# Feed-forward on tokens turned without their reciprocal root: the root multiplies the gate sums and the SiLU on GpSimd

## The chip, the cores and the metric

One Trainium2 chip, one of its cores. The metric is the device time in microseconds (us) of one execution; three runs of the kernel before gave 1812.40, 1813.27 and 1813.19 us, median 1813.19.

Engine names as in the profile: PE is TensorE (its weight loads are the row PEld), DVE is VectorE, ACT is ScalarE, POOL is GpSimd, SP is the engine that issues the weight DMAs.

## The reference, cut to what matters

256 tokens of width 1024 pass through two layers of the first block, then one layer of a second block with a 16-expert mixture. The change touches only the feed-forward of the two first layers:

```python
hn = rms_norm(h, norm_ffn[i])             # h * rsqrt(mean(h*h) + 1e-6) * gain
gu = hn @ w_gate_up[i]                    # 1024 -> 2 * 2816
h = h + (silu(gu[..., :D_FF]) * gu[..., D_FF:]) @ w_down[i]
```

With r the reciprocal root of a token (one number per token), hn @ W equals r * ((h * gain) @ W). So silu(gate) * up is silu(r * G) * r * U, where G and U are the products of the tokens that were not multiplied by r.

## The kernel before

All of it is one program with an instruction order written out by hand for each engine; the engines meet through semaphores (`wait_ge`, `then_inc`). There is no planner: what stands first in an engine's list is done first.

**Split products.** Matrix products keep f32 accuracy by splitting each operand into a high part (rounded to the fp32r type) and a low rest. The weights come in units of 128x2048 values, one DMA each, into a ring of six slots. ACT writes the high part of a unit (`high`, its copy is L853), DVE subtracts it from the unit and so writes the low part (`low`, L2204), and the PE needs both (`w_split`). `high(n)` may start when the buffer pair is free, which is when the unit two before it has been used (`w_used`).

**The head of a feed-forward.** The last unit of the output projection (`lay_last`) leaves four sums in PSUM. DVE adds them to the tokens `h` one by one (`add_piece`, L2321, semaphore `wo_add`), pieces 0 and 1 being the first 128 tokens. ACT squares each piece and sums the squares; from them come the mean (DVE), the root (ACT) and its reciprocal (DVE). Then half of each token tile is multiplied by the reciprocal on DVE (`scaled`) and half on ACT (`scaled_rest`) into `tok`. The PE turns `tok` by 16 transposes (`turn_scaled`, L1419), with matmuls on zeros between them (`keep_busy`, L1391). ACT evacuates the turned chunks times the gain as `xH` (`evac_norm`, L917), DVE the rests as `xL` (L2249), eight chunks of 128x256 each. The first matmul of the feed-forward (L1730) needs the first chunk of both.

**The steps of a feed-forward.** The 2816 hidden columns are eleven steps of 256. Step c uses three units: gate, up and down, numbered f0, f0+1 for step 1, and then gate, up of step c and down of step c-1: f0+2, f0+3, f0+4, and so on. The PE does gate(c), up(c), down(c-1) in turn; steps 2 to 9 are a loop of four rounds with two steps each. Around it:

- DVE (`gated`): sums the gate product of two PSUM banks into `s_sb` (L2538), `low(n + 2)`, sums the up product, waits for the SiLU, multiplies the two (L2553), `low(n + 3)`, and writes the low part of the product (L2557).
- ACT (`silu`, `hidden_high`): `high(n + 2)` as soon as the gate product is done, SiLU of the gate sums in place (L1061), `high(n + 3)`, later the high part of the product (L1066).
- In step 11 the DVE does `low(n + 3)` ahead of the multiplication, and that unit is the last down unit; its high part stands on ACT behind the SiLU. The high part of unit n + 2 was written before the step began, because that unit has buffers of its own. The last down products (`last_downs`) then need the low part of the last down unit and the low part of step 11's product (`hid_ok`).

GpSimd does nothing in a feed-forward before the change. Its list is: biases of layer 0's attention, biases of layer 1's attention (the first four of them while layer 0 still runs), later work of the second block.

Of the kernel before, what the change touches and what calls it, by code (L numbers as in the profile page):

```python
# [24 lines left out]
ALU = mybir.AluOpType  # L25
# [3 lines left out]
P = 128  # L29
# [35 lines left out]
def build(nc, x, mem, norm_mix, norm_mem, norm_ffn, norm_final, w_in_fox, b_fgate, w_in_moba,  # L65
# [4 lines left out]
    with ctx:  # L70
# [109 lines left out]
        oH = view(0, KD, S, split=True)  # L180
        pT = tok[:, :, :].rearrange("p b (h k q) -> p b h k q", h=2, k=NT)
# [217 lines left out]

        def dif_bias(n):  # L400

            return 2 * LAY_ADDS["bias"] + n
# [5 lines left out]
        sg_ok = [sem(f"sg_ok{L}") for L in range(2)]  # L408
# [354 lines left out]


# [74 lines left out]
        def _(act):  # L839
# [118 lines left out]
            for L in range(2):  # L958
# [84 lines left out]
                name = f"ffn{L}"  # L1043
                for i in range(2 * NT):
                    act.wait_ge(wo_add[L], i + 1)
                    square(h, i, i, scratch(i)).then_inc(nrm["sq"], 1)
                    if i % 2 == 1:
                        root(name, i // 2, i)
                        scaled_rest(name, h, tok, i // 2)
                evac_norm(name, ROW[name], 2)  # L1050
                high(wout_u[L][-1] + 2)
# [4 lines left out]
                def silu(n, par, c, i=None):  # L1056

                    product(n, i)
                    act.wait_ge(hid_f[L], hid_at(c, "gate") if i is None else i * 6 + hid_at(c, "gate"))
                    two = s_sb[:, 2 * par:2 * par + 2, :]  # L1060
                    act.activation(two, two, ACT.Silu).then_inc(sg_ok[L], 1)  # L1061
                    high(n + 3, i)
# [317 lines left out]
        def _(pe):  # L1380
# [29 lines left out]
            def turn_scaled(name, src, first):  # L1410

                for t in range(NT):
                    keep_busy((1, 7)[t], 0)
                    for b in range(4):
                        if b % 2 == 0:
                            pe.wait_ge(nrm[("diag", "rest")[b // 2]], norm_at(name, ("diag", "rest")[b // 2], t + 1))
                        for j in range(2):
                            k = 2 * b + j
                            mm = pe.transpose(b2(first + b)[:, j, P * t:P * t + P], src[:, t, P * k:P * k + P], ident[:, :])  # L1419
                        if t == NT - 1:  # L1420
                            mm.then_inc(nrm["tr"], 1)
                keep_busy(4, 0)
# [245 lines left out]
            for L in range(2):  # L1668
# [47 lines left out]
                turn_scaled(name, tok, 2)  # L1716
# [5 lines left out]
                def wide_unit(n, first, i=None):  # L1722

                    pe.wait_ge(w_split, n + 1 if i is None else i * RING + (n + 1))
                    for j in range(2):
                        for k in range(KD):
# [5 lines left out]
                            if k > 0:  # L1732
                                mm = pe.matmul(b2(first + j), wh, xHL[:, :, k, :], start=False, stop=k == KD - 1)  # L1733
                    mm.then_inc(w_used, 1)

                def gate_up(n, c, i=None):
# [57 lines left out]
                for b in range(4, 8):  # L1794
# [402 lines left out]
        def _(dve):  # L2197
# [134 lines left out]
            def added_roots(name, n, done, split):  # L2332

                add_piece(0, n, done)
                low_quarter(split, 0)
                add_piece(1, n, done)
                mean(name, 0)
                low_quarter(split, 1)
                add_piece(2, n, done)
                scaled(name, h, tok, 0)  # L2340
                add_piece(3, n, done)
                low_quarter(split, 2)
                mean(name, 1)
                scaled(name, h, tok, 1)
                low_quarter(split, 3)
# [129 lines left out]
            for L in range(2):  # L2475
# [65 lines left out]
                def gated(n, par, c, i=None):  # L2541

                    gate, up = (a[:, 2 * par:2 * par + 2, :] for a in (s_sb, p_sb))
                    summed(gate, 0, n, i)
                    low(n + 2, i)
                    if c < FFN_STEPS:
# [5 lines left out]
                    dve.wait_ge(sg_ok[L], c if i is None else i * 2 + c)  # L2552
# [447 lines left out]
```

## Time and profile before

| | |
|---|---|
| median of three runs | 1813.19 us (1812.40 to 1813.27) |
| span of the profiled execution | 1811.3 us |
| PE busy | 1438.4 us, 79% |
| DVE busy | 686.9 us, 38% |
| ACT busy | 532.6 us, 29% |
| POOL busy | 117.0 us, 6% |
| feed-forward of layer 0 | about 161 to 344 us |
| feed-forward of layer 1 | about 458 to 641 us |
| expert stage | from about 903 us to the end |

The profile shows one execution; its span of 1811.3 us is 1.9 us under the median of the timed runs. A row of a timeline says when a group of equal instructions started (us from the span's start), how long the group took, its engine, line, operation, tiles and shapes, their number, and in square brackets how long the engine had been idle just before and what released it. Neighbouring instructions of one engine overlap by some 0.1 us in these rows, so an engine that never waits shows starts that lie closer than the durations. "128x512 f32" is a tile of 128 partitions with 512 f32 values each.

### The profile page before, as it was taken

The numbers are of one execution on the slowest core, as the hardware profiler recorded it, in microseconds if no ns is written. First come the engines' busy times: TensorE is split into PE (matmuls) and PEld (weight loads), VectorE is DVE, ScalarE is ACT, GpSimd is POOL, SyncE is SP. The second block draws the span as 40 slices with busy tenths as digits, with TensorE's granted clock in tenths as the row PEclk, the third lists the DMA queues.
The fourth block names the chain that finished last, engine by engine and source line by source line (L and its number), as shares of the span: only waits on it lengthen the run. The fifth ranks groups of instructions, "written<-read, shape, count | busy, mean of one in ns | idle before, by whom it ended". The sixth has DMA issues, their size and how long they took to land.

```text
span 1811.3 us, 21347 instructions
## 1 busy us (share of the span) xinstructions
PE 1438.4 (79%) x8756; PEld 875.9 (48%) x8756; DVE 686.9 (38%) x1175; ACT 532.6 (29%) x873; POOL 117.0 (6%) x146
## 2 busy tenths in 40 slices
PE   7999999999999999999986656565565565566655
PEld 7887888887888889778631111111111111111111
DVE  5677666666666667887610000000000000000000
ACT  6545444645544476566510000000000000000000
POOL 0161000012000011042200000000000000000000
PEclk9999999999999999999998887887888778877788
DMA  8534555543455544425899999999999999999997
GB/s 266 179 136 136 187 187 186 168 156 119 163 187 191 191 162 141 140 95 187 336 418 428 428 427 428 428 428 428 428 428 427 427 428 428 428 428 428 428 428 333
DMA packets 130679, 541.83 MB, mean 299 GB/s; under 512 B 10157, under 2 KB 86146, under 8 KB 106146
## 3 DMA queue, kind: packets, MB, share of 16 engines
q1 hardware_dynamic: 130376, 540.46, 75.6%
q8 instruction: 61, 1.00, 0.2%
q0 software_dynamic: 48, 0.13, 0.0%
q14 instruction: 24, 0.20, 0.0%
q10 hardware_dynamic: 170, 0.04, 0.0%
HBM read 539.56 MB, written 1.05 MB: 298 GB/s over the span
## 4 chain that ended last, share of the span: by engine, by line
DMA 45%; PE 9%; DVE 2%; ACT 1%; issue 1%; SPq 0%; DVEq 0%; ACTq 0%
DMA ew<-in_expert_w_gate_dram 15%; DMA ew<-in_expert_w_down_dram 15%; DMA ew<-in_expert_w_up_dram 14%; PE bank L2130 3%; PE bank L1384 1%; PE bank L2170 1%; PE bank L1385 1%; PE bank L1386 1%; PE bank L2002 1%; DVE wHL L2204 1%; SPq L674 0%; PE bank L2108 0%; PE bank L2031 0%; DVE wHL L2810 0%; DVE nmax L2741 0%
## 5 line engine op out<-in xcount | busy, mean ns | idle before, releaser
L2130 PE MATMUL bank<-ew,xeT 128*32 128x512 f32 x2048 | 321.1, 760 | 222.4 <-DMA ew<-in_expert_w_up_dram 124.8
L2204 DVE TENSOR_TENSOR wHL<-ring,wHL 128x2048 fp32r<-128x2048 f32 (+1 forms) x119 | 272.2, 2289 | 105.6 <-ACT wHL L853 105.1
L853 ACT ACTIVATE wHL<-ring 128x2048 fp32r<-128x2048 f32 (+1 forms) x124 | 236.6, 1908 | 238.4 <-PE bank L1733 132.2
L2130 PEld LDWEIGHTS bank<-ew,xeT 128*32 128x32 f32 x2048 | 62.5, 125 | 473.1 <-DMA ew<-in_expert_w_up_dram 204.9
L2170 PE MATMUL bank<-ew,tok 128*32 128x512 f32 x960 | 156.2, 784 | 102.9 <-DMA ew<-in_expert_w_down_dram 96.7
L1733 PE MATMUL bank<-xHL,wHL 128*128 128x512 f32 x588 | 210.0, 396 | 0.0
L2965 DVE TENSOR_TENSOR tok<-tok,bank 128x512 f32<-128x512 f32 x16 | 11.0, 687 | 505.1 <-PE bank L2130 505.1
L1731 PE MATMUL bank<-xHL,wHL 128*128 128x256 f32 x672 | 174.1, 279 | 0.0
L2971 DVE TENSOR_TENSOR h<-h,bank 128x512 f32<-128x512 f32 x60 | 37.5, 682 | 307.2 <-PE bank L2184 307.2
L2170 PEld LDWEIGHTS bank<-ew,tok 128*32 128x32 f32 x960 | 30.3, 127 | 212.5 <-DMA ew<-in_expert_w_down_dram 142.3
L1731 PEld LDWEIGHTS bank<-xHL,wHL 128*128 128x128 f32 x672 | 126.6, 188 | 8.2
L1733 PEld LDWEIGHTS bank<-xHL,wHL 128*128 128x128 f32 x588 | 110.4, 188 | 22.1
L1384 PE MATMUL bank<-xHL,wHL 128*128 128x256 f32 x384 | 113.1, 295 | 0.6 <-DVE wHL L2204 0.4
L1385 PE MATMUL bank<-xHL,wHL 128*128 128x256 f32 x384 | 108.5, 282 | 0.0
L1386 PE MATMUL bank<-xHL,wHL 128*128 128x256 f32 x384 | 108.4, 282 | 0.0
L1364 ACT ACTIVATE tok<-bank 128x512 f32<-128x512 f32 x16 | 9.6, 597 | 279.2 <-PE bank L2130 279.2
L1366 ACT ACTIVATE gate_hi<-bank 128x256 f32<-128x256 f32 x16 | 6.1, 384 | 289.8 <-PE bank L2145 289.8
L1371 ACT ACTIVATE tok<-bank 128x512 f32<-128x512 f32 (+1 forms) x16 | 9.3, 584 | 267.5 <-PE bank L2170 250.6
L1386 PE MATMUL bank<-wHL,hidL 128*128 128x512 f32 (+1 forms) x224 | 86.4, 386 | 0.0
L1384 PEld LDWEIGHTS bank<-xHL,wHL 128*128 128x128 f32 x384 | 73.2, 191 | 9.1 <-issue 5.8
L1384 PE MATMUL bank<-wHL,hidH 128*128 128x512 f32 (+1 forms) x192 | 74.3, 387 | 0.3 <-DVE wHL L2204 0.3
L1385 PE MATMUL bank<-wHL,hidH 128*128 128x512 f32 (+1 forms) x192 | 73.8, 385 | 0.0
(378 smaller groups left out, 2164.9 us busy)
## 6 DMA issues: line engine op xcount, KB each, us to landing
ew<-in_expert_w_gate_dram SPq DMA_DIRECT2D x64, 2048.0 KB, 45.9
ew<-in_expert_w_up_dram SPq DMA_DIRECT2D x64, 2048.0 KB, 46.2
ew<-in_expert_w_down_dram SPq DMA_DIRECT2D x62, 2048.0 KB, 46.3
ring<-in_w_gate_up_dram SPq DMA_DIRECT2D x44, 1024.0 KB, 5.0
ring<-in_w_down_dram SPq DMA_DIRECT2D x22, 1024.0 KB, 4.8
ring<-in_w_in_dram SPq DMA_DIRECT2D x22, 1024.0 KB, 5.0
ring<-in_w_out_dram SPq DMA_DIRECT2D x12, 1024.0 KB, 4.8
ring<-in_w_in_fox_dram SPq DMA_DIRECT2D x10, 1024.0 KB, 9.2
```

The lines of the kernel that those rows point to most:

```text
L853: act.activation(split_part(n, 0, 0, w.stop), ring[:, slot(n), w], ACT.Copy).then_inc(w_hi, 1)
L1384: pe.matmul(out, lh, rh, start=start, stop=False)
L1385: pe.matmul(out, lh, rl, start=False, stop=False)
L1386: return pe.matmul(out, ll, rh, start=False, stop=stop)
L1731: pe.matmul(b2(first + j)[:, 0, :], wl, xH[:, k, :], start=False, stop=False)
L1733: mm = pe.matmul(b2(first + j), wh, xHL[:, :, k, :], start=False, stop=k == KD - 1)
L2002: mm = pe.matmul(bank[j][:, 0:S], dqT[HD * j:HD * j + HD, hd, P * qt:P * qt + P], dkT(hd)[HD * j:HD * j + HD, :], start=True, stop=True)
L2130: mm = pe.matmul(bank[half][32 * j:32 * j + 32, :], xeT[:, k, CAP * e:CAP * e + CAP], w_[:, m, 512 * j:512 * j + 512], start=(k == 0), sto ...
L2170: mm = pe.matmul(bank[3][32 * (2 * c + r):32 * (2 * c + r) + 32, :], hT[:, m_, 32 * j:32 * j + 32], w_[:, m_, 512 * c:512 * c + 512], star ...
L2204: op = dve.tensor_tensor(split_part(n, 1, c0, c1 - c0), ring[:, slot(n), c0:c1], split_part(n, 0, c0, c1 - c0).bitcast(F32), ALU.subtract)
L2965: dve.tensor_tensor(hid, sg, bank[1][:, :], ALU.mult).then_inc(e_hid, 1)
L2971: dve.tensor_tensor(hv, hv, bank[4 + q][:, :], ALU.add).then_inc(e_add, 1)
```

## The change

The tokens are turned as they are (`turn_raw` reads `h`, waits only for the adds and has two fillers behind it instead of twelve around it). The multiplications by the reciprocal root into `tok` are gone from DVE and ACT. The fourth square and the second root stand behind the evacuation on ACT; `high` of the unit f0+1 is split in two halves around the evacuation. The reciprocals and two diagonal matrices are made by DVE in step 1, after the first gate sum. In the middle of the up product of step 1 the PE multiplies ones with these diagonals (`root_rows`), which puts the 256 reciprocals in every partition; DVE copies them into `root_row` (part of the arena that is free then). In each of the eleven steps GpSimd multiplies the gate sums by `root_row` before the SiLU and the SiLU by `root_row` after it (`by_roots`); ACT's SiLU waits for the first, DVE's multiplication for the second, both through the semaphore `by_root`.

```diff
@@ semaphore positions @@
+        root_row = view(0, S)
+        def sg_at(L, c):
+            return L * FFN_STEPS + c
+        def root_at(L, c, k):
+            return 2 * (L * FFN_STEPS + c) - {"gate": 1, "silu": 0}[k]
@@ gpsimd, behind each layer's attention biases @@
+                def by_roots(c, par, i=None):
+
+                    two = s_sb[:, 2 * par:2 * par + 2, :]
+                    roots_ = root_row.rearrange("p (a n) -> p a n", a=1).broadcast_to([P, 2, S])
+                    pool.wait_ge(hid_f[L], hid_at(c, "gate") if i is None else i * 6 + hid_at(c, "gate"))
+                    pool.tensor_tensor(two, two, roots_, ALU.mult).then_inc(by_root, 1)
+                    pool.wait_ge(sg_ok, sg_at(L, c) if i is None else i * 2 + sg_at(L, c))
+                    pool.tensor_tensor(two, two, roots_, ALU.mult).then_inc(by_root, 1)
+
+                pool.wait_ge(nrm["rest"], norm_at(f"ffn{L}", "rest", 2))
+                by_roots(1, 0)
+                with pool.Fori(0, FFN_STEPS // 2 - 1) as i:
+                    by_roots(2, 1, i)
+                    by_roots(3, 0, i)
+                by_roots(FFN_STEPS - 1, 1)
+                by_roots(FFN_STEPS, 0)
@@ scalar @@
+                def high_half(n, part):
+
+                    w = slice(SLOT // 2 * part, SLOT // 2 * part + SLOT // 2)
+                    act.wait_ge(full[slot(n)], landed_at(n))
+                    act.wait_ge(w_used, paired[paired.index(n) - 2] + 1)
+                    op = act.activation(split_part(n, 0, w.start, SLOT // 2), ring[:, slot(n), w], ACT.Copy)
+                    if part == 1:
+                        op.then_inc(w_hi, 1)
+
                 for i in range(2 * NT):
+                    if i == 2 * NT - 1:
+                        high_half(wout_u[L][-1] + 2, 0)
+                        evac_norm(name, ROW[name], 2)
+                        high_half(wout_u[L][-1] + 2, 1)
                     act.wait_ge(wo_add[L], i + 1)
                     square(h, i, i, scratch(i)).then_inc(nrm["sq"], 1)
                     if i % 2 == 1:
                         root(name, i // 2, i)
-                        scaled_rest(name, h, tok, i // 2)
-                evac_norm(name, ROW[name], 2)
-                high(wout_u[L][-1] + 2)
                 preload(ACT.Silu)
...
                     product(n, i)
-                    act.wait_ge(hid_f[L], hid_at(c, "gate") if i is None else i * 6 + hid_at(c, "gate"))
+                    act.wait_ge(by_root, root_at(L, c, "gate") if i is None else i * 4 + root_at(L, c, "gate"))
@@ tensor @@
-            def turn_scaled(name, src, first):
+            def turn_raw(added, first):
 
                 for t in range(NT):
-                    keep_busy((1, 7)[t], 0)
                     for b in range(4):
-                        if b % 2 == 0:
-                            pe.wait_ge(nrm[("diag", "rest")[b // 2]], norm_at(name, ("diag", "rest")[b // 2], t + 1))
+                        pe.wait_ge(added, 2 * t + (b // 2 if t else 1) + 1)
...
-                keep_busy(4, 0)
+                keep_busy(2, 0)
+
+            def root_rows(name):
+
+                for t in range(NT):
+                    pe.wait_ge(nrm["diag"], norm_at(name, "diag", t + 1))
+                    mm = pe.matmul(bank[4][:, P * t:P * t + P], ones_e[:, 0:P], diag(t), start=True, stop=True)
+                mm.then_inc(nrm["rest"], 1)
...
-                turn_scaled(name, tok, 2)
+                turn_raw(wo_add[L], 2)
...
-                        wide_unit(n + 1, 2, i)
+                        wide_unit(n + 1, 2, i, (lambda: root_rows(name)) if c == 1 else None)
...
-                for b in range(4, 8):
+                for b in (5, 6, 7, 4):
+                    if b == 4:
+                        pe.wait_ge(nrm["rest"], norm_at(name, "rest", 2))
                     pe.matmul(bank[b][:, :], zeros[:, 0:P], zeros[:, :], start=True, stop=False)
@@ vector @@
             def added_roots(name, n, done, split):
 
-                add_piece(0, n, done)
-                low_quarter(split, 0)
-                add_piece(1, n, done)
-                mean(name, 0)
-                low_quarter(split, 1)
-                add_piece(2, n, done)
-                scaled(name, h, tok, 0)
-                add_piece(3, n, done)
-                low_quarter(split, 2)
+                for i in range(4):
+                    add_piece(i, n, done)
+                    if i == 1:
+                        mean(name, 0)
+                    low_quarter(split, i)
                 mean(name, 1)
-                scaled(name, h, tok, 1)
-                low_quarter(split, 3)
...
                     summed(gate, 0, n, i)
+                    if c == 1:
+                        root(name, 0)
+                        root(name, 1)
                     low(n + 2, i)
+                    if c == 1:
+                        dve.wait_ge(nrm["rest"], norm_at(name, "rest", 1))
+                        dve.tensor_copy(root_row, bank[4][:, 0:S]).then_inc(nrm["rest"], 1)
...
-                    dve.wait_ge(sg_ok[L], c if i is None else i * 2 + c)
+                    dve.wait_ge(by_root, root_at(L, c, "silu") if i is None else i * 4 + root_at(L, c, "silu"))
```

## Rows read from the trace of the kernel before

**Rows 1.** Page, part 4: chain that ended last, shares of the span by engine.

```profile
DMA 45%; PE 9%; DVE 2%; ACT 1%; issue 1%; SPq 0%; DVEq 0%; ACTq 0%
```

**Rows 2.** Windows: us, busy (count) PE, PEld, DVE, ACT, POOL; clock, DMA.

```profile
190.00:207.00 17.00, 17.00 (x92) 14.54 (x91) 10.65 (x9) 6.98 (x6) 0.00 (x0) 1.00 0.54 187
```

**Rows 3.** Timeline of PE, head of layer 0: start, us, what.

```profile
156.40 0.39 PE L1391 MATMUL bank<-zeros 128*128 128x512 bf16 x1
...
159.14 1.09 PE L1419 MATMUL bank<-ident,tok 128*128 128x128 f32 x8
...
161.12 0.47 PE L1730 MATMUL bank<-xHL,wHL 128*128 128x512 f32 x1
```

**Rows 4.** Timeline of ACT, head of layer 0.

```profile
159.62 3.03 ACT L917 ACTIVATE xHL<-bank,cols 128x256 fp32r<-128x256 f32 x8 [0.30 <-PE bank L1419]
...
162.49 1.97 ACT L853 ACTIVATE wHL<-ring 128x2048 fp32r<-128x2048 f32 x1
```

**Rows 5.** Timeline of DVE, head of layer 0.

```profile
156.59 0.69 DVE L2321 TENSOR_TENSOR h<-h,bank 128x512 f32<-128x512 f32 x1
...
160.49 3.23 DVE L2249 SCALAR_TENSOR_TENSOR xHL<-bank,cols,xHL 128x256 fp32r<-128x256 f32 x8 [0.81 <-ACT xHL L917]
...
164.49 2.29 DVE L2204 TENSOR_TENSOR wHL<-ring,wHL 128x2048 fp32r<-128x2048 f32 x1 [0.77 <-ACT wHL L853]
...
167.21 1.29 DVE L2538 TENSOR_REDUCE s_sb<-bank 128x256 f32<-128x512 f32 x2 [0.43 <-PE bank L1733]
```

**Rows 6.** Timeline of PE, f32 matmuls of 128 columns in the prologue.

```profile
27.71 3.74 PE L1405 MATMUL bank<-pT_sb,h 128*128 128x128 f32 x32
```

**Rows 7.** Timeline of DVE, one step inside the loop.

```profile
197.84 2.29 DVE L2204 TENSOR_TENSOR wHL<-ring,wHL 128x2048 fp32r<-128x2048 f32 x1 [0.66 <-ACT wHL L853]
...
201.48 1.29 DVE L2538 TENSOR_REDUCE p_sb<-bank 128x256 f32<-128x512 f32 x2 [1.35 <-PE bank L1733]
```

**Rows 8.** Timeline of DVE, last step of layer 0.

```profile
328.90 1.29 DVE L2538 TENSOR_REDUCE s_sb<-bank 128x256 f32<-128x512 f32 x2 [1.29 <-PE bank L1733]
...
330.10 2.28 DVE L2204 TENSOR_TENSOR arena_r<-ring,arena_r 128x2048 fp32r<-128x2048 f32 x1
...
332.75 2.29 DVE L2204 TENSOR_TENSOR wHL<-ring,wHL 128x2048 fp32r<-128x2048 f32 x1 [0.36 <-ACT wHL L853]
...
334.95 0.68 DVE L2553 TENSOR_TENSOR p_sb<-s_sb,bank 128x512 f32<-128x512 f32 x1
...
336.33 0.69 DVE L2557 TENSOR_TENSOR hidL<-p_sb,hidH 128x512 fp32r<-128x512 f32 x1 [0.70 <-ACT hidH L1066]
```

**Rows 9.** Timeline of DVE, last step of layer 1, one row.

```profile
629.93 2.29 DVE L2204 TENSOR_TENSOR wHL<-ring,wHL 128x2048 fp32r<-128x2048 f32 x1 [0.37 <-ACT wHL L853]
```

**Rows 10.** Timeline of ACT, last step of layer 0.

```profile
330.28 0.63 ACT L1061 ACTIVATE s_sb<-s_sb 128x512 f32<-128x512 f32 x1 [3.19 <-DVE s_sb L2538]
...
330.82 1.90 ACT L853 ACTIVATE wHL<-ring 128x2048 fp32r<-128x2048 f32 x1
```

**Rows 11.** Timeline of PE, last step of layer 0: last product.

```profile
337.19 0.45 PE L1384 MATMUL bank<-wHL,hidH 128*128 128x512 f32 x1
```

**Rows 12.** Timeline of DVE beside GpSimd's work.

```profile
95.42 2.29 DVE L2204 TENSOR_TENSOR wHL<-ring,wHL 128x2048 fp32r<-128x2048 f32 x1
...
119.82 2.56 DVE L2204 TENSOR_TENSOR wHL<-ring,wHL 128x2048 fp32r<-128x2048 f32 x1 [0.70 <-ACT wHL L853]
```

**Rows 13.** Timeline of POOL beside the first of these.

```profile
95.46 2.78 POOL L758 TENSOR_SCALAR bias_sb<-arena,Ft 128x128 f32<-128x128 f32 x1 [2.85 <-DVE nmax L2444]
...
98.77 0.62 POOL L758 TENSOR_SCALAR bias_sb<-arena,Ft 128x128 f32<-128x128 f32 x1
```

**Rows 14.** Lines L798 and L768: durations ns min/median/max, first and last start.

```profile
L798 POOL TENSOR_TENSOR arena<-arena,ss x8: 1037/1064/3157, 781.7 to 791.0; 128x512 f32<-128x512 f32 x8
...
L768 POOL TENSOR_TENSOR tok<-h,arena x3: 1287/1292/1310, 637.2 to 645.2; 128x512 f32<-128x512 f32 x3
```

**Rows 15.** Windows, as in rows 2, in the expert stage.

```profile
951.00:959.00 8.00, 5.04 (x32) 0.95 (x32) 0.00 (x0) 0.00 (x0) 0.00 (x0) 0.79 1.00 428
```

More of the change, by code:

```diff
@@ L407, in build @@
         wo_add = [sem(f"wo_add{L}") for L in range(3)]
-        sg_ok = [sem(f"sg_ok{L}") for L in range(2)]
+        sg_ok, by_root = sem("sg_ok"), sem("by_root")
         hid_f = [sem(f"hid_f{L}") for L in range(2)]
@@ L1058, in silu @@
                     product(n, i)
-                    act.wait_ge(hid_f[L], hid_at(c, "gate") if i is None else i * 6 + hid_at(c, "gate"))
+                    act.wait_ge(by_root, root_at(L, c, "gate") if i is None else i * 4 + root_at(L, c, "gate"))
                     two = s_sb[:, 2 * par:2 * par + 2, :]
-                    act.activation(two, two, ACT.Silu).then_inc(sg_ok[L], 1)
+                    act.activation(two, two, ACT.Silu).then_inc(sg_ok, 1)
                     high(n + 3, i)
@@ L1408, in transposes @@
                             mm.then_inc(nrm["tr"], 1)
-            def turn_scaled(name, src, first):
+            def turn_raw(added, first):
                 for t in range(NT):
-                    keep_busy((1, 7)[t], 0)
                     for b in range(4):
-                        if b % 2 == 0:
-                            pe.wait_ge(nrm[("diag", "rest")[b // 2]], norm_at(name, ("diag", "rest")[b // 2], t + 1))
+                        pe.wait_ge(added, 2 * t + (b // 2 if t else 1) + 1)
                         for j in range(2):
                             k = 2 * b + j
-                            mm = pe.transpose(b2(first + b)[:, j, P * t:P * t + P], src[:, t, P * k:P * k + P], ident[:, :])
+                            mm = pe.transpose(b2(first + b)[:, j, P * t:P * t + P], h[:, t, P * k:P * k + P], ident[:, :])
                         if t == NT - 1:
                             mm.then_inc(nrm["tr"], 1)
-                keep_busy(4, 0)
+                keep_busy(2, 0)
[4 more added lines that the diff above has]
+                mm.then_inc(nrm["rest"], 1)
             def turn_tile(name, src, t, banks):
@@ L1715, in _, with wide_unit @@
                 name = f"ffn{L}"
-                turn_scaled(name, tok, 2)
+                turn_raw(wo_add[L], 2)
                 normed(name)
                 f0 = ffn_u[L]
-                def wide_unit(n, first, i=None):
+                def wide_unit(n, first, i=None, halfway=None):
                     pe.wait_ge(w_split, n + 1 if i is None else i * RING + (n + 1))
@@ L1733, in wide_unit @@
                                 mm = pe.matmul(b2(first + j), wh, xHL[:, :, k, :], start=False, stop=k == KD - 1)
+                        if halfway is not None and j == 0:
+                            halfway()
                     mm.then_inc(w_used, 1)
```

## The prediction, made before the changed kernel was run

> **What bounds the kernel now.** I read the page's chain first, then the windows, then the timelines of each engine around the two feed-forwards. The chain ends in the experts' weights: 45% of the span is DMA, 9% PE [rows 1]. That part starts only after both feed-forwards, and nothing in it becomes cheaper or dearer, so a microsecond won or lost in a feed-forward moves all that follows by one microsecond; I count it one to one. Inside a feed-forward the PE is the bound: in 17 us of the loop it is busy for 17.00, at granted clock 1.00, while DVE is busy for 10.65, ACT for 6.98 and POOL for nothing [rows 2]. What DVE, ACT and POOL do costs time only where the PE has to wait: at the head of a feed-forward, where the tokens are turned, and at its tail, where the last product has nothing behind it. Both layers have the same pattern, so each sum counts twice.
>
> **The head: what is saved.** Before, the second tile's transposes start at 159.14, behind square, root, reciprocal and multiplication; ACT's evacuation starts 0.48 later at 159.62 [rows 3, 4]. After, the PE can turn the first tile directly behind the output projection, where now the first filler stands (156.40). A 128-column f32 matmul or transpose repeats every 3.74 / 32 = 0.117 us [rows 6], so eight take 0.94 and the second tile starts at 157.34. Its first half needs add 2, long done; its second half needs add 3, which runs 156.59 to 157.28 [rows 5] and is just in time. With the same 0.48 the evacuation starts at 157.82, 1.80 earlier. ACT is free by then: add 3 releases at 156.6 the buffer pair for the first half of f0+1, and half of a copy of 1.97 us [rows 4] is about 1.0, so 157.65. DVE's evacuation follows by the same 0.87 and takes the same 3.23 [rows 5]; it paces the first half of the gate product. So the first matmul moves from 161.12 [rows 3] to about 159.3, and the end of the gate product by 1.80. The low part of f0+1 now starts at 158.69 + 3.23 = 161.92 and ends at 164.2, before the gate product's new end at 165.2; it keeps its cover. Bounds of this gain: 1.3 if ACT's half copy delays the evacuation by half a microsecond, 2.0 if the PE starts at once. I take 1.80.
>
> **The head: what is added.** Two f32 matmuls of 128 columns in the middle of the up product: 2 x 0.117 = 0.23, and about 0.1 for changing from one kind of matmul to the other. Does the PE wait for the diagonals? DVE's first gate sum takes 1.29 from 167.21 [rows 5], four small operations follow (0.8 us by my estimate from the 0.16 to 0.25 that such ones take there), so they are ready at 169.3; the middle of the up product is at about 169.8. Half a microsecond of cover; without it the PE would wait for the same chain. The copy of the row lies behind `low(f0+2)`, done near 172.0, ahead of the wait for bank 4 at about 173. I take +0.33 (0.2 to 0.8). Fewer fillers cost nothing: the gap before the first matmul is 0.5 us.
>
> **The loop: nothing.** Per step GpSimd gets two multiplications of 128x512. Nearest rows: 1.29 for three different tiles, 1.04 to 1.06 in place with a repeated operand [rows 14]. The gate sum of a step ends at 197.17. GpSimd runs 197.25 to 198.54 and the SiLU to 199.25. DVE's `low` wants to start at 197.84 and ends at 200.13 [rows 7]. Rows 12 and 13 show what such a meeting costs: a GpSimd operation that takes 0.62 alone took 2.78 when a DVE subtraction of two tiles in memory had started 0.04 before it, so it ended 0.5 behind the DVE; where GpSimd was first, the DVE's 2.29 became 2.56. Here GpSimd is first: `low` ends at about 200.8, and the PE wants that unit at about 201.3. The second multiplication is then held until 200.8 and ends at 202.1. DVE's up sum runs to 202.77 anyway [rows 7], so its multiplication is not later. Cover of 0.5 and 0.7 us. Up to 0.5 us more per operation costs nothing.
>
> The Trainium skill, page SBUF — State Buffer, section "Who interferes with whom", says that DVE instructions with two inputs in SBUF and GpSimd instructions that read SBUF exclude each other for a whole instruction, and that who starts first wins. The trace agrees, with 2.78 against 0.62. The page GPSIMD Engine Reference, section 3.1, gives 4497 ns for a GpSimd tensor_tensor of 2048 f32; by proportion 512 take 1.12 us (an estimate), which would make each layer's tail 0.17 us shorter than by the 1.29 used below. No row has exactly this form.
>
> **The tail: what is lost.** In step 11 this turns round. The gate sum runs 328.90 to 330.19, and DVE goes on at once with `low(n + 2)`, 330.10 to 332.38 [rows 8], because that unit's high part is ready. GpSimd is released at 330.2 to 330.3, behind it, and is held.
> - First multiplication: ends at 332.38 + 1.29 - 0.09 (by the held row: 97.71 + 0.62 - 0.09 = 98.24 [rows 12, 13]) = 333.58.
> - SiLU: 333.67 instead of 330.28 [rows 10], 3.39 later.
> - ACT's `high` of the last down unit stands behind it (330.82 to 332.72 before [rows 10]), DVE's `low` behind that (332.75), the multiplication (334.95) and the low part of the product (336.33 to 337.02) [rows 8]: all 3.39 later, since none had cover. The second GpSimd multiplication lies in ACT's copy (334.4 to 335.7) and costs nothing.
> - The PE began the last down product at 337.19 [rows 11], so there was 0.1 us of cover: it waits 3.29 us.
> The same stands in layer 1, where `low` of the last down unit starts at 629.93 with the same 0.37 of waiting [rows 9]. In layer 0 GpSimd goes on at once with four attention biases that it did much earlier before; they can meet DVE's `low`, as in the 2.56 row, for 0 to 0.3 us: I take 0.1. Behind the wait, DVE's work on the next norm follows its own list, so nothing gives this back. Bounds: 1.04 instead of 1.29 makes it 3.04, a slow handoff 3.7.
>
> **Sum.** Per layer -1.80 + 0.33 + 3.29 = +1.82; twice, and 0.1, is +3.7. Span 1811.3 + 3.7 = 1815.0; with the 1.9 us between span and median, 1816.9, that is 1817.
>
> **Rivals.**
> - *GpSimd first in step 11.* If GpSimd takes the memory before DVE, its operation ends at 331.5, the SiLU at 332.2, ACT's copy at 334.1; the second multiplication waits for `low(n + 2)` (then to 333.7), ends at 334.9 and holds the next `low` to 336.9. That is 1.95 late, 1.88 on the PE: +0.41 per layer, 1814.0. Against it: DVE's instruction is queued behind the sum, GpSimd must first see a semaphore, and 0.04 us decided in rows 12 and 13.
> - *No holding at all (the other side).* Place: the same step. If these two tiles don't exclude each other and the operation takes 1.04, only that operation and a handoff are added: 1.13 late, 1.03 on the PE, and 1.03 - 1.47 = -0.44 per layer, 1812.3. It decides at 1.47: any lateness below that is not slower. Against it: the 2.78 row.
> - *The loop's cover breaks.* If an operation takes over 0.5 us more than 1.29 (the operand repeated over a row is in no row), each step makes the PE wait: 22 steps by some 0.5 us, +11, 1828. Against it: the repeated operand of rows 14 was the faster one.
> - *The clock falls after the 3.3 us wait.* In the expert stage the granted clock was 0.79 over 8 us where the PE was busy for 5.04 [rows 15]. 4 us at the level of 1.2 GHz instead of 2.4 would cost 2 us per layer, 1821. Against it: the wait lies between stretches of full load.
> - *The change does less than it says at the head* (1.3 instead of 1.80): inside the forecast's range, 1818.
>
> **How the numbers follow.** Forecast 0.69 (1817.0; own range 1815.6 to 1818.4), GpSimd first 0.13, no holding 0.08, loop 0.05, clock 0.05. The range from 1813.7 to 1819.5 leaves out no holding, loop, clock and a little: under 2 in 10. About 0.2% (3.6 us) is what a measurement tells from no change; the bound 1816.8 lies inside the forecast. Slower by more than 0.2%: 0.42 from the forecast and 0.10 from loop and clock, 0.52. Within 0.2%: 0.27 + 0.13 + 0.05 = 0.45. Faster: 0.03.
>
> **What would show it.** ACT's evacuation 1.8 earlier relative to the end of the output projection; two short f32 matmuls in the first up product and no idle PE there; PE still 17.00 of 17 in the loop; in step 11 a GpSimd row of about 3.3 us beside DVE's `low`, a SiLU 3.4 later relative to the gate sum, and 3.3 us of idle PE before the last down product, in both layers. A SiLU of step 11 under 1.5 us late, or idle PE in the loop, would make the prediction wrong.

## The result and the profile after

The changed kernel takes **1820.02 us** (median of 5 runs, 1819.39 to 1820.27) against 1813.19 (1812.40 to 1813.27, 5 runs): ratio 1.0039, 95% interval 1.0028 to 1.0050, slower by 6.8 us. The forecast was 1817.0, its range 1813.7 to 1819.5: the direction is right, the time lies 0.5 us beyond the range.

The profiled execution took 1819.39 us with a span of 1817.6, 6.3 more than before. The page's group of the down product's first matmuls, which had 0.3 us of idle time before the change, now waits for the low part of the product (columns: busy us, mean ns, then idle us before it and the releaser with its own share):

```profile
L1421 PE MATMUL bank<-wHL,hidH 128*128 128x512 f32 (+1 forms) x192 | 75.9, 395 | 6.7 <-DVE hidL L2603 6.3
```

6.3 us of new idle time looks like the whole loss, but it isn't. I took the same instruction of both kernels at each border of a stage and subtracted (us from the start of the span):

| PE instruction | before | after | shift | added in between |
|---|---|---|---|---|
| first after the output projection, layer 0 | 156.40 | 155.72 | -0.68 | -0.68 |
| first down matmul of the last step, layer 0 | 334.44 | 332.29 | -2.15 | -1.47 |
| first matmul of the last product, layer 0 | 337.19 | 338.38 | +1.19 | +3.34 |
| first turn of the next norm | 344.30 | 348.01 | +3.71 | **+2.52** |
| first after the output projection, layer 1 | 453.56 | 457.25 | +3.69 | -0.02 |
| first down matmul of the last step, layer 1 | 631.62 | 633.89 | +2.27 | -1.42 |
| first matmul of the last product, layer 1 | 634.37 | 639.98 | +5.61 | +3.34 |
| first turn of the next norm | 641.96 | 649.19 | +7.23 | **+1.62** |
| first matmul of the experts | 901.78 | 908.66 | +6.88 | -0.35 |
| end of the span | 1811.3 | 1817.6 | +6.3 | -0.58 |

**The head** is as forecast. PE's timeline of the kernel after at the head of layer 0 (start us, us, what; this answers to [rows 3]):

```profile
155.72 1.91 PE L1454 MATMUL bank<-ident,h 128*128 128x128 f32 x16
157.68 0.38 PE L1428 MATMUL bank<-zeros 128*128 128x512 bf16 x1
158.51 0.47 PE L1772 MATMUL bank<-xHL,wHL 128*128 128x512 f32 x1 [0.45 <-DVE xHL L2295]
...
167.20 0.61 PE L1463 MATMUL bank<-pT_sb,ones_e 128*128 128x128 f32 x4
```

The first gate matmul comes 158.51 - 155.72 = 2.79 us after the output projection's end, before 161.12 - 156.40 = 4.72 [rows 3]: 1.93 gained. The net of the head and the whole loop is -1.47, so the two root rows cost 0.46, and the loop nothing. The trace shows the 0.46 where it arises: the root rows hold the up product up by 0.36 (167.20 to 167.56), and the matmul behind them takes some 0.1 longer to the next one than the others do.

**The loop.** Window of the kernel after, the same 17 us as [rows 2]: PE is still busy for all of it, and GpSimd has 3.84 us of work.

```profile
190.00:207.00 17.00, 17.00 (x91) 14.58 (x91) 11.50 (x10) 7.09 (x6) 3.84 (x2) 1.00 0.55 187
```

The timelines of POOL and of DVE in it show two conflicts per step. GpSimd starts first at 195.10, so DVE's `low` lasts 2.85 instead of 2.29 [rows 7]; then GpSimd meets `low` and lasts 2.56 instead of 1.29. Neither reaches the PE: `low` ends at 198.54, and the PE starts on that unit at 199.13.

```profile
195.10 1.29 POOL L778 TENSOR_TENSOR s_sb<-s_sb,arena 128x512 f32<-128x512 f32 x1 [12.04 <-DVE s_sb L2578]
197.14 2.56 POOL L780 TENSOR_TENSOR s_sb<-s_sb,arena 128x512 f32<-128x512 f32 x1 [0.74 <-ACT s_sb L1098]
```

```profile
195.69 2.85 DVE L2250 TENSOR_TENSOR wHL<-ring,wHL 128x2048 fp32r<-128x2048 f32 x1 [0.66 <-ACT wHL L879]
```

**The tail.** First DVE's timeline in layer 0's last step (it answers to [rows 8]), then POOL's, ACT's (compare [rows 10]) and PE's ([rows 11]):

```profile
326.75 1.29 DVE L2578 TENSOR_REDUCE s_sb<-bank 128x256 f32<-128x512 f32 x2 [1.29 <-PE bank L1775]
327.96 2.28 DVE L2250 TENSOR_TENSOR arena_r<-ring,arena_r 128x2048 fp32r<-128x2048 f32 x1
333.95 2.29 DVE L2250 TENSOR_TENSOR wHL<-ring,wHL 128x2048 fp32r<-128x2048 f32 x1 [3.71 <-ACT wHL L879]
336.16 0.68 DVE L2599 TENSOR_TENSOR p_sb<-s_sb,bank 128x512 f32<-128x512 f32 x1
337.54 0.69 DVE L2603 TENSOR_TENSOR hidL<-p_sb,hidH 128x512 fp32r<-128x512 f32 x1 [0.69 <-ACT hidH L1103]
```

```profile
328.12 3.27 POOL L778 TENSOR_TENSOR s_sb<-s_sb,arena 128x512 f32<-128x512 f32 x1 [12.03 <-DVE s_sb L2578]
332.19 1.31 POOL L780 TENSOR_TENSOR s_sb<-s_sb,arena 128x512 f32<-128x512 f32 x1 [0.80 <-ACT s_sb L1098]
```

```profile
331.48 0.63 ACT L1098 ACTIVATE s_sb<-s_sb 128x512 f32<-128x512 f32 x1 [6.54 <-POOL s_sb L778]
332.02 1.90 ACT L879 ACTIVATE wHL<-ring 128x2048 fp32r<-128x2048 f32 x1
```

```profile
338.38 0.77 PE L1421 MATMUL bank<-wHL,hidH 128*128 128x512 f32 x1 [3.17 <-DVE hidL L2603]
338.94 0.63 PE L1422 MATMUL bank<-wHL,hidH 128*128 128x512 f32 x1
339.37 0.63 PE L1423 MATMUL bank<-wHL,hidL 128*128 128x512 f32 x1
...
343.63 0.63 PE L1421 MATMUL bank<-arena_r,hidH 128*128 128x512 f32 x1
344.06 0.44 PE L1422 MATMUL bank<-arena_r,hidH 128*128 128x512 f32 x1
344.34 0.39 PE L1423 MATMUL bank<-arena_r,hidL 128*128 128x512 f32 x1
```

DVE starts `low` at 327.96, GpSimd 0.16 later, and GpSimd's multiplication ends at 331.39, 1.15 behind `low`. ACT's rows: the SiLU starts 4.73 us after the gate sum's start, before 330.28 - 328.90 = 1.38: 3.35 late. All this is the forecast's chain. (The last product starts 3.34 us behind the place where it would follow without a wait, 335.04; the profile counts 3.17 of it as idle, because it lets a matmul end 0.16 behind the start of the next one.) What the forecast does not have is in the last rows: behind the wait the matmuls follow each other every 0.43 us (338.94, 339.37), and only from 344.06 every 0.23 us. Windows of the kernel after, columns as in rows 2 (the clock is the third number from the end):

```profile
331.00:335.00 4.00, 4.00 (x25) 3.37 (x23) 1.05 (x1) 3.52 (x3) 3.02 (x4) 1.00 0.79 262
335.00:338.00 3.00, 0.20 (x1) 0.00 (x0) 2.31 (x3) 1.84 (x3) 2.84 (x3) 0.89 0.16 38
338.00:344.00 6.00, 5.62 (x13) 4.47 (x14) 3.51 (x5) 3.52 (x5) 0.94 (x1) 0.50 0.80 262
344.00:350.00 6.00, 6.00 (x31) 4.88 (x30) 5.04 (x10) 3.28 (x9) 0.00 (x0) 0.99 0.53 166
```

and in layer 1:

```profile
637.00:640.00 3.00, 0.03 (x1) 0.06 (x1) 2.31 (x4) 1.84 (x3) 0.00 (x0) 1.00 0.26 42
640.00:645.00 5.00, 5.00 (x15) 4.00 (x16) 3.19 (x4) 3.12 (x5) 1.27 (x1) 0.66 0.78 261
```

The same 6 us in the kernel before, after a last product that had no wait:

```profile
338.00:344.00 6.00, 6.00 (x28) 4.83 (x26) 5.25 (x8) 3.58 (x9) 0.00 (x0) 1.00 0.83 272
```

In 338 to 344 the PE is just as busy (5.62 against 6.00) but gets 13 matmuls done instead of 28: granted clock 0.50, the level of 1.2 GHz, until about 344, after the PE had been idle for 3.17 us. In layer 0 the clock fell within the idle stretch (0.89 in 335 to 338), in layer 1 only after the matmuls had come back (1.00 in 637 to 640, 0.66 in 640 to 645). That is the +2.52, and in layer 1, where the low stretch is shorter, the +1.62. In layer 0 the slow matmuls took 0.24 more than the 2.52; the kernel before had 0.24 us of idle PE ahead of the next turn (344.30), which they used up.

### The profile page after: what moved, and what is told of

Its sections match the earlier page's. It is cut to its first block, busy times and chain, and to the rows that moved or that the text cites. A ratio compares the mean times of both kernels' runs of the same rounds, so it can differ in the third digit from the quotient of the medians.

```text
span 1817.6 us, 21432 instructions
## 1 busy us (share of the span) xinstructions
PE 1431.4 (79%) x8739; PEld 877.1 (48%) x8744; DVE 695.8 (38%) x1177; ACT 531.7 (29%) x871; POOL 200.5 (11%) x190
## 4 chain that ended last, share of the span: by engine, by line
DMA 45%; PE 9%; DVE 2%; ACT 1%; issue 1%; SPq 0%; DVEq 0%; ACTq 0%
DMA ew<-in_expert_w_up_dram 15%; DMA ew<-in_expert_w_gate_dram 15%; DMA ew<-in_expert_w_down_dram 14%; PE bank L2176 3%; PE bank L2216 1%; PE bank L1421 1%; PE bank L1423 1%; PE bank L1422 1%; PE bank L2048 1%; DVE wHL L2250 1%; SPq L683 0%; PE bank L2154 0%; PE bank L2077 0%; DVE wHL L2856 0%; DVE nmax L2787 0%
## 5 line engine op out<-in xcount | busy, mean ns | idle before, releaser
L2176 PE MATMUL bank<-ew,xeT 128*32 128x512 f32 x2048 | 325.7, 769 | 225.2 <-DMA ew<-in_expert_w_up_dram 125.9
L2250 DVE TENSOR_TENSOR wHL<-ring,wHL 128x2048 fp32r<-128x2048 f32 (+1 forms) x119 | 282.2, 2373 | 108.2 <-ACT wHL L879 107.8
L879 ACT ACTIVATE wHL<-ring 128x2048 fp32r<-128x2048 f32 (+1 forms) x122 | 232.6, 1906 | 213.0 <-PE bank L1775 108.1
L2216 PE MATMUL bank<-ew,tok 128*32 128x512 f32 x960 | 150.2, 757 | 107.8 <-DMA ew<-in_expert_w_down_dram 100.9
```

Source lines behind the costliest of these rows:

```text
L879: act.activation(split_part(n, 0, 0, w.stop), ring[:, slot(n), w], ACT.Copy).then_inc(w_hi, 1)
L2176: mm = pe.matmul(bank[half][32 * j:32 * j + 32, :], xeT[:, k, CAP * e:CAP * e + CAP], w_[:, m, 512 * j:512 * j + 512], start=(k == 0), sto ...
L2216: mm = pe.matmul(bank[3][32 * (2 * c + r):32 * (2 * c + r) + 32, :], hT[:, m_, 32 * j:32 * j + 32], w_[:, m_, 512 * c:512 * c + 512], star ...
L2250: op = dve.tensor_tensor(split_part(n, 1, c0, c1 - c0), ring[:, slot(n), c0:c1], split_part(n, 0, c0, c1 - c0).bitcast(F32), ALU.subtract)
```

## The experiments

**Theory.** Three terms, all per layer: the head gives 1.47 back; the tail waits 3.3 because GpSimd is held by DVE and two weight splits stand behind the SiLU; and that wait makes the granted clock fall, which costs 2.5 and 1.6 more. **Rivals.** The slow stretch has a cause of its own, not the idle PE (a collision with the DMA, or GpSimd's load); the 3.27 us are the multiplication's own time and not holding; part of the loss sits in the loop. The kernel before ran beside each of them on the same chip: 1812.83 (33 runs, one chip) beside the kernels without step 11's roots, with the filled wait, with the multiplications on DVE and with both together; 1812.67 (33 runs, another chip) beside the other four. Each experiment has 11 runs. The changed kernel wasn't run again beside them: where a time below is compared with its 1820.0, the two were taken apart, and the kernel before differed by 0.4 and 0.5 us between those occasions (1813.19, 1812.83, 1812.67). The stretches of the traces don't have this uncertainty.

### Step 11 without its root multiplications

```diff
...
                 by_roots(FFN_STEPS - 1, 1)
-                by_roots(FFN_STEPS, 0)
...
-                    act.wait_ge(by_root, root_at(L, c, "gate") if i is None else i * 4 + root_at(L, c, "gate"))
+                    if c == FFN_STEPS:
+                        act.wait_ge(hid_f[L], hid_at(c, "gate"))
...
+                    if c == FFN_STEPS:
+                        dve.wait_ge(sg_ok, sg_at(L, c))
...
```

In step 11 of both layers the gate sum and the SiLU stay without their root, so this kernel computes something else; it serves only to price the tail.

> The changed kernel without GpSimd's two multiplications in step 11 of each layer (the root is left out of that step's gate sums and SiLU; steps 1 to 10 keep theirs). Theory A (the tail): in the changed kernel's profile the last down product starts 3.34 us later than the head's gain allows, in both layers, and the PE then runs some matmuls at the lower of its two clock levels, which shows as 2.52 and 1.62 us more until the next turn. Without the two multiplications both go: the PE waits 0.1 us as before the change, the granted clock stays 1.00, and only the head's gain of 1.47 and 1.42 us is left: 1813.2 - 2.9 = 1810.3. Theory B (GpSimd's 20 multiplications in steps 1 to 10 of each layer, with DVE's slower low parts beside them, cost the time): nine tenths or more of the cost stay, about 1819. Theory C (the loss lies outside the feed-forwards, in how the experts' transfers fall): about 1820.

1809.97 (1809.41 to 1811.34), ratio 0.9985 [0.9976, 0.9994]. DVE's timeline in the last step has the pattern of before: 0.37 us between the two splits, 2.2 after that the product.

```profile
326.85 1.29 DVE L2580 TENSOR_REDUCE s_sb<-bank 128x256 f32<-128x512 f32 x2 [1.29 <-PE bank L1777]
328.05 2.28 DVE L2252 TENSOR_TENSOR arena_r<-ring,arena_r 128x2048 fp32r<-128x2048 f32 x1
330.70 2.29 DVE L2252 TENSOR_TENSOR wHL<-ring,wHL 128x2048 fp32r<-128x2048 f32 x1 [0.37 <-ACT wHL L878]
332.91 0.68 DVE L2604 TENSOR_TENSOR p_sb<-s_sb,bank 128x512 f32<-128x512 f32 x1
```

So one step of eleven carries the whole loss. Without it the change wins 2.86 us, 1.43 per layer, near the head's 1.80 - 0.33 = 1.47 of the forecast. In the trace, the stretch from the output projection's end to the last step's down product is 1.40 shorter than before in both layers (176.64 against 178.04, 176.65 against 178.06); ten steps with GpSimd's 20 multiplications per layer cost nothing that can be measured.

### The wait filled with work for the PE

```diff
+                    pe.wait_ge(hid_f[L], hid_at(FFN_STEPS, "gate"))
+                    keep_busy(14, 0)
                     pe.wait_ge(w_split, n + 1)
                     pe.wait_ge(hid_ok[L], FFN_STEPS)
```

> The changed kernel with 14 matmuls on zeros (0.23 us each, 3.2 us) in front of the PE's wait for the last down product in both layers. Theory A with the clock as its consequence: the wait of 3.34 us stays, but the PE stays busy through it, so the matmuls behind it start at the higher level; the 2.52 and 1.62 us go, and the time is 1820.0 - 4.1 = 1815.9, at granted clock 1.00 up to 900 us. If the lower clock has another cause than the wait (the theory that it belongs to the stage or comes with GpSimd's work), the slow stretches at 338 to 344 and 641 to 644 us stay and so does 1820. If the fillers delay the product themselves: above 1820.

1816.87 (1815.59 to 1818.04), ratio 1.0022 [1.0013, 1.0031], 3.2 us less than the changed kernel and 1.0 over the expected median. The profiled execution has a span of 1813.8, 3.8 less. PE's timeline and the window behind it:

```profile
335.19 3.20 PE L1428 MATMUL bank<-zeros 128*128 128x512 bf16 x14
338.53 0.47 PE L1421 MATMUL bank<-wHL,hidH 128*128 128x512 f32 x1
```

```profile
334.00:341.00 7.00, 6.86 (x31) 4.13 (x31) 6.20 (x6) 5.80 (x6) 4.84 (x4) 1.00 0.57 188
```

From the first down matmul of the last step to the last product it is 6.09 us, as in the changed kernel, so the product is as late as ever and the fillers don't delay it. Yet the next turn comes 7.15 us after it (345.68) instead of 9.63. GpSimd's, DVE's and ACT's work there is the same. Only the idle PE is gone, and with it the low clock, in both layers. This separates the terms: the stretch behind the last product is 2.48 shorter in layer 0 and 1.60 in layer 1 (7.61 against 9.21), together 4.08 of the 4.14 us. The span fell by 3.8, because the rest of this execution was 0.3 longer; between the medians it is 3.2.

### Step 11's multiplications on DVE

```diff
-                by_roots(FFN_STEPS, 0)
...
+                    if c == FFN_STEPS:
+                        dve.wait_ge(hid_f[L], hid_at(c, "gate"))
+                        dve.tensor_tensor(gate, gate, roots_, ALU.mult).then_inc(by_root, 1)
                     low(n + 2, i)
...
+                    if c == FFN_STEPS:
+                        dve.wait_ge(sg_ok, sg_at(L, c))
+                        dve.tensor_tensor(gate, gate, roots_, ALU.mult).then_inc(by_root, 1)
```

> The changed kernel with step 11's two multiplications on DVE instead of GpSimd, the first behind the gate sum, the second in front of the product's multiplication; all else in the same order. Theory A (what costs is that GpSimd stands behind DVE's low part, and the chain SiLU, high part, low part behind it): one operation of 0.69 us ahead of the SiLU and one of 0.69 ahead of the product make the last down product 1.3 to 1.4 us late instead of 3.34. 1810.3 + 2.7 = 1813.0 if the clock stays up in so short a wait, up to 1817 if it falls as before. A theory that the two extra multiplications cost alike wherever they are: 1820.

1812.69 (1811.07 to 1815.63), ratio 1.0001 [0.9992, 1.0010]. DVE and PE in layer 0:

```profile
328.49 0.69 DVE L2590 TENSOR_TENSOR s_sb<-s_sb,arena 128x512 f32<-128x512 f32 x1
329.10 2.29 DVE L2249 TENSOR_TENSOR arena_r<-ring,arena_r 128x2048 fp32r<-128x2048 f32 x1
```

```profile
336.90 0.47 PE L1420 MATMUL bank<-wHL,hidH 128*128 128x512 f32 x1 [1.28 <-DVE hidL L2609]
```

The wait falls from 3.17 to 1.28 in both layers, and the window 338 to 344 has clock 1.00 again. 1.9 us less of waiting, twice, would be 3.8; the kernel is 7.3 faster. The difference, 3.5, is again the clock's: behind the last product the trace is 2.49 and 1.64 shorter, 4.13 together; with 3.8 of shorter waits that is 7.9, of which the span shows 6.8, because this execution was 1.1 longer elsewhere. (Two of the eleven executions took 1815.2 and 1815.6, over 2 us more than the rest; none of them was profiled, so a fall of the clock there is not excluded.)

### GpSimd made first in step 11

```diff
+                    if c == FFN_STEPS:
+                        dve.wait_ge(by_root, root_at(L, c, "gate"))
                     low(n + 2, i)
```

> As after, but in step 11 DVE starts the low part of the second product's unit only when GpSimd's first root multiplication has ended (a wait added). If GpSimd was held by DVE's instruction: the multiplication takes 1.29 instead of 3.27, the SiLU of step 11 comes 1.95 earlier, the second one is held behind the low part (to about 335.1) and everything to the last product comes 1.2 to 1.4 earlier: wait about 1.9 us. If the clock then stays up: 1820.0 - 2 x 1.3 - 4.1 = 1813.3; if it falls after 1.9 us too: 1817.4. Rival (the 3.27 is the operation's own time on this operand): the multiplication still takes about 3.3, now with DVE behind it, and the time rises by 2 x 2.3 to 1824 or more.

1816.27 (1813.37 to 1817.73), ratio 1.0018 [1.0009, 1.0027]. POOL's, DVE's and PE's timelines in layer 0, then a window of each layer behind the wait:

```profile
328.78 1.29 POOL L778 TENSOR_TENSOR s_sb<-s_sb,arena 128x512 f32<-128x512 f32 x1 [12.03 <-DVE s_sb L2578]
330.88 2.68 POOL L780 TENSOR_TENSOR s_sb<-s_sb,arena 128x512 f32<-128x512 f32 x1 [0.81 <-ACT s_sb L1098]
```

```profile
330.11 2.29 DVE L2250 TENSOR_TENSOR arena_r<-ring,arena_r 128x2048 fp32r<-128x2048 f32 x1 [1.41 <-POOL s_sb L778]
332.64 3.06 DVE L2250 TENSOR_TENSOR wHL<-ring,wHL 128x2048 fp32r<-128x2048 f32 x1 [0.24 <-ACT wHL L879]
```

```profile
337.88 0.47 PE L1421 MATMUL bank<-wHL,hidH 128*128 128x512 f32 x1 [2.01 <-DVE hidL L2605]
```

```profile
338.00:341.80 3.80, 3.80 (x11) 2.96 (x12) 2.89 (x3) 2.98 (x5) 1.58 (x1) 0.58 0.80 227
...
638.00:642.00 4.00, 4.00 (x19) 3.30 (x18) 3.57 (x5) 3.38 (x8) 1.29 (x1) 1.00 0.69 249
```

The multiplication takes 1.29 when it starts alone, so its 3.27 was holding: DVE only had to start later. The second one is now the held one (2.68), and in turn it lengthens the next split to 3.06. The wait is 2.01 and 1.97 us, near the 1.88 that the forecast's rival gave it. The clock did both things in one execution: it fell behind 2.01 us in layer 0 and stayed up behind 1.97 in layer 1. Without any fall the time would be 1820.0 - 4.1 - 2 x 1.2 = 1813.5, and two of the eleven runs are there (1813.4, 1813.8); the others lie between 1815.3 and 1817.7, where falls in one layer or both would put them. Only one execution was profiled, so the sorting of the others is an inference from their times.

### The splits ahead of the sum and the SiLU, GpSimd kept

```diff
+                    if c == FFN_STEPS:
+                        low(n + 2)
                     summed(gate, 0, n, i)
...
+                    if c == FFN_STEPS:
+                        high(n + 3)
                     act.wait_ge(by_root, root_at(L, c, "gate") if i is None else i * 4 + root_at(L, c, "gate"))
```

The first is DVE's low part of step 10's down unit, which the PE uses in step 11, now ahead of the gate sum; the second is ACT's high part of the last down unit, now ahead of the SiLU. At their old places both are left out for step 11.

> As after, with step 11's weight splits moved ahead: DVE's low part of the second product's unit before the gate sum, ACT's high part of the last down unit before the SiLU. GpSimd keeps all root multiplications. If the tail's loss is GpSimd being held behind a DVE split and the splits standing behind the SiLU: DVE goes from the gate sum (ending near 329.0) straight to the low part of the last down unit (to 331.3), GpSimd's first multiplication is still held, ends near 332.6, SiLU to 333.2, second multiplication unheld to 334.6, product from 334.6 instead of 336.16. The last down product starts 1.5 us earlier, its wait is about 1.7 instead of 3.17 us. If the clock stays up after 1.7 us (as after 1.28 in the run with the multiplications on DVE): 1820.0 - 2 x 1.5 - 4.1 = 1812.9. If the clock still falls: 1817. Rival (the order of the splits doesn't matter, only GpSimd's time does): 1820, wait 3.2.

1813.10 (1812.02 to 1814.52), ratio 1.0001 [0.9992, 1.0010]. GpSimd is still held for 3.27 us, now by the other split, but no split stands behind the SiLU any more:

```profile
336.87 0.47 PE L1424 MATMUL bank<-wHL,hidH 128*128 128x512 f32 x1 [1.46 <-DVE hidL L2609]
```

The wait is 1.46 and 1.38 instead of 3.17, with the clock at 1.00 behind both. So the order of the work around the SiLU alone is worth 1.75 us of the wait, and the engine alone, by the kernel with the multiplications on DVE, 1.89.

### Both together

The multiplications of step 11 on DVE, and the splits ahead as above.

> As the kernel with step 11's multiplications on DVE, and in step 11 the low part of unit n+2 ahead of the gate sum on DVE (its high part is ready by then) and the high part of unit n+3 ahead of the SiLU on ACT. Theory A: the gate sum ends 0.9 us later, the first multiplication 0.7 after it, the SiLU 0.6; beside these ACT's high part and DVE's low part of the last unit are done early; the product's multiplication is then 0.3 to 0.5 us earlier than before the change, the PE doesn't wait, and the whole gain of the head is left: 1810.3, as without the multiplications. If the order of the high and low parts is not what makes the SiLU's lateness expensive: as e3, 1813 or more.

1810.34 (1809.41 to 1812.30), ratio 0.9989 [0.9980, 0.9998], as expected. A wait of 0.24 us stayed in both layers, because the second multiplication stood behind a wait for the PE's up product:

```profile
332.64 0.69 DVE L2609 TENSOR_TENSOR s_sb<-s_sb,arena 128x512 f32<-128x512 f32 x1 [0.70 <-PE bank L1425]
```

With it ahead of that wait:

```diff
                         low(n + 3)
-                        dve.wait_ge(w_used, n + 2)
                         dve.wait_ge(sg_ok, sg_at(L, c))
                         dve.tensor_tensor(gate, gate, roots_, ALU.mult).then_inc(by_root, 1)
+                        dve.wait_ge(w_used, n + 2)
```

> As the reordered kernel with step 11's multiplications on DVE, but the second multiplication stands ahead of the wait for the PE's up product. There it waited 0.70 us for the PE and left 0.24 us of idle PE before the last down product. Now both are gone: 0 to 0.1 us of wait per layer, 1810.3 - 2 x 0.24 = 1809.8 (1809.3 to 1810.4), ratio to before 0.9985. Rival (the tail isn't on the path any more): 1810.3, as before this edit.

**1809.63** (1808.48 to 1810.76), ratio 0.9983 [0.9974, 0.9992]. PE's last product follows without a gap (it starts 0.22 after the matmul ahead):

```profile
335.73 0.39 PE L1425 MATMUL bank<-arena_r,hidL 128*128 128x512 f32 x1
335.95 0.39 PE L1423 MATMUL bank<-wHL,hidH 128*128 128x512 f32 x1
```

This version is faster than both kernels, by 3.0 us and by some 10, and as fast as the one that leaves step 11's roots out. The step from 1810.34 to 1809.63 is within the spread of the runs, and the two ran on different chips (against their own kernel before, 0.9989 and 0.9983, with intervals that overlap); that the idle time is gone in both layers is what the trace shows (2.75 us to the last product, as before the change, instead of 3.15).

### The kernel before with the splits ahead

The same reordering in the kernel before, to see whose gain the 3 us are.

> The kernel before with the same reordering of the splits in step 11. If the 1810.3 of the reordered kernel comes from the head of the feed-forward, this one gains nothing, since the PE has no wait there: 1812.8, within 0.5 us of before, ratio 1.000. Rival (the reordering itself is what wins): 1810 to 1811, ratio 0.9988.

1812.41 (1811.83 to 1813.52), ratio 0.9998 [0.9989, 1.0007]: no difference clear of the noise. The last product had no wait to lose: it follows 2.75 us behind the first down matmul, as before. The order of the splits only gives step 11 the room that the roots need, and the 3 us come from the head, as the kernel without step 11's roots shows too (2.86, with the splits at their old places).

## Why the prediction was wrong

Its steps, in its order (us per layer where nothing else is said):

| Step | forecast | measured | |
|---|---|---|---|
| first gate matmul earlier | -1.80 | -1.93 | right |
| root rows on the PE | +0.33 | +0.46 | near; PE doesn't wait for the diagonals |
| loop | 0 | 0 | right: PE 17.00 of 17 |
| SiLU of step 11 late | 3.39 | 3.35 | right, and by the mechanism named |
| last product late | +3.29 | +3.34 in both layers | right |
| biases of layer 0 | +0.1 | 0 | `low` beside them takes 2.29, as alone; 3.34 in both layers |
| clock behind the wait | 0 (rival, chance 0.05) | +2.52 and +1.62 | **the step that failed** |
| outside of the change | 0 | -0.68 before layer 0, -0.9 behind layer 1 | differs from execution to execution, see below |

The mechanism forecast for head and tail was right to 0.15 us a term. The root rows came near by luck: the 32 records of [rows 6] are 16 matmuls in the kernel, each shown as two, so an f32 matmul of 128 columns takes two times 0.117, and the two root rows 0.47 instead of 0.23; the trace has them as four records 0.11 apart, and nothing is left for the 0.1 of changing the kind of matmul.

The forecast failed where it dropped the rival *the clock falls after the 3.3 us wait* with the sentence "the wait lies between stretches of full load", and so had no term for slow matmuls in its sum; they took 4.1 us. Full load on both sides did not keep the clock: in the trace the PE is busy for 4.00 of 4 us ahead of the idle stretch, is idle for 3.17, and then runs at 0.50 for 5.7 us in layer 0 (338.38 to 344.06) and, from 1.0 us behind the wait on, for 3.3 in layer 1 (640.98 to 644.27), though busy all the while. The fill experiment is the proof, since it changes nothing but whether the PE works during the wait. The forecast's own price for that case, 2 us per layer and 1821, was within a microsecond; what was wrong was the 0.05. It had one row on the clock [rows 15], from a stage with gaps of its own, and none at all on a single gap of 3 us. With no row to exclude it, this rival deserved a much larger chance (by my judgement 0.3 or more), and the range should have reached over 1821.

The Trainium skill, page TensorE: Matmul & The Clock Gate, section "Part 1: The HAM clock gate (the "warmup" mystery)", says that the array's clock passes a gate set by how busy the PE has been recently, and that there are two levels. So by the page it is recent idleness that brings the lower level, and the load in front of the wait, on which the forecast relied, is no reason against it. The trace agrees with that much: 0.50 behind the wait, under full load. Which gaps are long enough in this kernel is told by its own rows: 3.17 us were in both layers, 1.46 were not, and near 2 us (2.01 and 1.97) it went both ways.

Of the rivals, *GpSimd first* is what the added wait in step 11 makes: it was priced at a wait of 1.88 and gave 2.01 and 1.97; the cause that was given against it (DVE's instruction is queued behind the sum, GpSimd must see a semaphore first) holds in the trace, by 0.16 us. *No holding at all* did not happen; its nearest relative, the multiplications on DVE, has a wait of 1.28 and 1812.7, about where that rival was put (1812.3). *The loop's cover breaks*: no. The prediction had `low` end some 0.67 later and 0.5 of cover left; it grew by 0.56, and 0.59 was left (198.54 to 199.13). *Less at the head*: no, 0.13 more.

Outside of the change, some 1.6 us are gained that no step speaks of: 0.68 before the first feed-forward's head is reached, where the two kernels do the same work, and 0.9 behind the second one. The other traces show that they come and go from one execution to the next. Layer 0's output projection ends between 155.72 and 156.56 in the eight traces that have the change, and at 156.40 and 156.31 in the two that haven't it; from the first matmul of the experts to the end of the span it is 908.9 us in the changed kernel, 909.5 before, and 908.5 to 909.8 in the others; between the turn behind layer 1 and the experts it is 259.5 against 259.8, and 259.5 to 259.8 in the others. The spans of the kernel before went from 1810.0 to 1812.4 over 33 runs on one chip. So the profiled execution came nearer to the forecast than its terms did, by luck: the terms of the two layers add up to 4.39 and 3.54, 7.9 us together, against the 6.3 of its span.

## What to carry to other kernels

Price an idle stretch of the PE twice: its own length, and the matmuls behind it, which may run at half the clock. Here waits of 3.17 us made the next stage 5.9 and 5.0 us later, and waits up to 1.46 us cost only themselves in every execution profiled. An operation that is free in a loop, where a matmul stream covers it, is to be costed anew in the last step, where its whole chain (here a GpSimd operation held by DVE, a SiLU, a split on ACT, one on DVE) ends at the PE: move whatever in that chain is ready ahead of it, and put the new operation on the engine that is already at that place in the chain. Here either of the two alone gave 1813.1 and 1812.7, about the time of before; with both the gain at the head stayed (1810.3 and 1809.6).

## What the runs showed of the hardware

- The granted clock fell under work that was dense on both sides of one gap. Idle stretches of 1.28 (twice), 1.38, 1.46 and 1.97 us left it at 1.00; 2.01 and 3.17 (twice) did not. The low stretch lasted to 5.7 us behind the matmul that ended the gap in layer 0 of the changed kernel; the other two, 3.3 and 3.4 us long, began 1.0 and 0.8 us behind it, with matmuls at full rate in between.
- A GpSimd multiplication of 128x512 with the second operand repeated takes 1.29 to 1.31 alone, and 2.56, 2.68 or 3.27 beside a DVE subtraction of two tiles in memory that started first. Where GpSimd started first, the DVE instruction of 2.29 took 2.85 or 3.06. The Trainium skill, page SBUF — State Buffer, section "Who interferes with whom", says that these exclude each other and that the first wins; the trace agrees in both directions, and the pair of kernels that differ by one wait in step 11 shows it for one and the same instruction, 3.27 against 1.29.
